# Neighbourhood attention: the value product with queries on the partitions, and the softmax division behind it

**Profile.** The page is one execution under the profiler, slowest core; times in us unless marked ns, Lnnn a source line. Parts: engine busy times, 40 slices in busy tenths (PEclk is TensorE's granted clock), DMA queues, the critical chain, the costliest instruction groups (busy, mean ns, idle before and its releaser), DMA issues.

```text
span 2145.6 us, 24861 instructions
## 1 busy us (share of the span) xinstructions
PE 1856.7 (87%) x9954; PEld 1102.5 (51%) x9954; DVE 725.3 (34%) x1172; ACT 444.2 (21%) x792; POOL 109.6 (5%) x150
## 2 busy tenths in 40 slices
PE   6999999999999699999999899999997666666664
PEld 3887766666777533333333388877885221112111
DVE  2263354654333512221222345467455100001001
ACT  2322233332222300000000342344333000000000
POOL 2070000000000000000000232000000000000000
PEclk9999999999999899999999999999998877869688
DMA  9423233344447479999999853354787899999996
GB/s 309 115 84 92 81 119 106 104 128 128 139 131 273 173 326 422 422 422 422 422 422 422 274 162 90 117 147 124 208 238 297 356 421 421 421 423 421 422 422 264
DMA packets 268871, 562.66 MB, mean 262 GB/s; under 512 B 11964, under 2 KB 208620, under 8 KB 219628
## 3 DMA queue, kind: packets, MB, share of 16 engines
q1 hardware_dynamic: 266412, 554.14, 68.6%
q0 software_dynamic: 1824, 5.12, 1.2%
q10 hardware_dynamic: 544, 2.10, 0.2%
HBM read 560.27 MB, written 1.05 MB: 262 GB/s over the span
## 4 chain that ended last, share of the span: by engine, by line
PE 69%; DMA 21%; DVE 5%; issue 2%; SPq 1%; ACT 1%; POOL 1%; POOLq 0%; DVEq 0%; ACTq 0%; PEldq 0%
PE PS L676 44%; PE PS L1100 17%; DMA arena<-in_moe_w 9%; DMA e_wr<-in_moe_w 6%; DMA nab<-in_moe_w 4%; PE PS L737 2%; PE PS L1051 2%; DMA ring<-in_w_mod 2%; PE PS L870 1%; PE PS L892 1%; SPq L654 1%; DVE wr L1521 1%; DVE arena L1567 0%; PE PS L1078 0%; PE PS L758 0%
## 5 line engine op out<-in xcount | busy, mean ns | idle before, releaser
L676 PE MATMUL PS<-hTr,wr 128*128 128x512 f32 (+1 forms) x2688 | 517.4, 349 | 5.2 <-DVE hTr L1555 5.2
L676 PEld LDWEIGHTS PS<-hTr,wr 128*128 128x128 f32 x2688 | 430.2, 191 | 73.2 <-issue 10.8
L1100 PE MATMUL PS<-arena 128*32 128x512 f32 (+1 forms) x960 | 307.8, 711 | 80.2 <-DMA nab<-in_moe_w 41.8
L1521 DVE TENSOR_TENSOR wr<-ring,wr 128x1024 fp32r<-128x1024 f32 x152 | 187.8, 1237 | 228.6 <-ACT wr L1166 228.4
L1166 ACT ACTIVATE wr<-ring 128x1024 fp32r<-128x1024 f32 x152 | 160.6, 1057 | 298.6 <-PE PS L676 281.8
L1100 PE MATMUL PS<-e_h,arena 128*64 128x512 f32 (+1 forms) x624 | 166.6, 705 | 49.5 <-DMA arena<-in_moe_w 43.7
L1100 PE MATMUL PS<-arena,e_h 128*64 128x512 f32 (+1 forms) x576 | 165.0, 683 | 39.6 <-DMA e_wr<-in_moe_w 20.6
L676 PE MATMUL PS<-wr,hTr 128*128 128x512 f32 x816 | 189.5, 393 | 4.1 <-DVE wr L1521 2.2
L1100 PEld LDWEIGHTS PS<-arena 128*32 128x32 f32 (+1 forms) x960 | 82.6, 140 | 209.2 <-issue 204.4
L676 PEld LDWEIGHTS PS<-wr,hTr 128*128 128x128 f32 x816 | 153.1, 189 | 38.1 <-DVE wr L1521 3.4
L1904 DVE TENSOR_TENSOR x<-x,PS 128x512 f32<-128x512 f32 x80 | 55.0, 687 | 244.9 <-PE PS L676 244.9
(11 more groups left out here) (172 smaller groups left out, 1883.1 us busy)
## 6 DMA issues: line engine op xcount, KB each, us to landing
arena<-in_moe_w SPq DMA_DIRECT2D x192, 1024.0 KB, 18.1
e_h<-in_moe_w SPq DMA_DIRECT2D x90, 1024.0 KB, 18.8
ring<-in_w_in SPq DMA_DIRECT2D x136, 512.0 KB, 4.5
e_wr<-in_moe_w SPq DMA_DIRECT2D x64, 1024.0 KB, 20.5
ring<-in_w_mod SPq DMA_DIRECT2D x96, 512.0 KB, 6.0
nab<-in_moe_w SPq DMA_DIRECT2D x32, 1024.0 KB, 22.2
ring<-in_w_br SPq DMA_DIRECT2D x64, 256.0 KB, 5.7
ring<-in_w_out SPq DMA_DIRECT2D x16, 512.0 KB, 4.0
```

Source lines behind the costliest of these rows:

```text
L676: return nc.tensor.matmul(o, a, b, start=first, stop=last)
L1100: ins = nc.tensor.matmul(PS[g * R:(g + 1) * R, bank + h, :], src[:, k, g * R:(g + 1) * R], space[:, kk * D + h * 512:kk * D + (h + 1) * 51 ...
L1521: nc.vector.tensor_tensor(wr[:, j % 2, 1, :], ring[:, slot, :], wr[:, j % 2, 0, :].bitcast(f32), ALU.subtract).then_inc(w_lo.sem, 1)
```

**Old kernel.**

| | before |
|---|---|
| time, median of 3 | 2147.45 us (2146.54 to 2148.15) |
| time of the profiled execution | 2147.45 us, span 2145.6 us |
| TensorE busy | 1856.7 us (87%) |
| VectorE busy | 725.3 us (34%) |
| ScalarE busy | 444.2 us (21%) |
| chain that ended last | PE 69%, DMA 21%, DVE 5%; line 892 1%, line 870 1% |

**Task.**

```python
def dense_attend(q, k, v, heads, dh):
    ...
    s = jnp.einsum('bqhd,bkhd->bhqk', qh, kh).astype(jnp.float32) * (dh ** -0.5)
    p = jax.nn.softmax(s, axis=-1).astype(v.dtype)
    return jnp.einsum('bhqk,bkhd->bqhd', p, vh).reshape(B, Q, heads * dh)

def na_latent(q, k, v, k_ctx, v_ctx, rpb):
    ...
    s = jnp.concatenate([s_loc.reshape(B, NA_HEADS, GRID_W, nloc), s_ctx], axis=-1)
    p = jax.nn.softmax(s, axis=-1).astype(v.dtype)
    p_loc = p[..., :nloc].reshape(B, NA_HEADS, GRID_W, kr, NA_WIN_C)
    p_ctx = p[..., nloc:]
    return jnp.einsum('bhqij,biqjhd->bqhd', p_loc, vwin) + jnp.einsum('bhqk,bkhd->bqhd', p_ctx, vc)
```

**Modification.** For na blocks the operands of the value product trade places: the transposed probabilities (128 keys x 128 queries) become the stationary operand and the values (128 keys x 64 channels) move, so bank 4 holds the result with queries on the partitions; the loop over the two heads is now outside that over the key tiles. VectorE no longer divides the na probabilities; it keeps the reciprocal sums of the group in `nar`, and multiplies bank 4 by them once per group into `on`. The na groups then take the same four transposes as the differential ones, and ScalarE stores from their bank. Differential blocks compute the same as before.

```diff
--- before.py
+++ after.py
@@ -179,7 +179,7 @@
     nb = len(blocks)
     units = []
     for i in range(attention_slots(l)):
-        if i >= 7 and (i - 7) % 4 == 0 and (i - 7) // 4 < nb // 8:
+        if i >= 7 and (i - 7) % 4 == 0 and (i - 7) // 4 < nb // 4:
             units.append(dict(kind="o", g=(i - 7) // 4, by="act", slot=i))
         if 0 <= i - 1 < nb:
             units.append(dict(kind="p", b=i - 1, a=0, by="act", slot=i))
@@ -348,6 +348,7 @@
         vst = small[:, 56:80].rearrange("p (a b) -> p a b", a=4)
         vmv = small[:, 80:88].rearrange("p (a b) -> p a b", a=4)
         vms, vrstd = small[:, 88:92], small[:, 92:96]
+        nar = small[:, 96:128].rearrange("p (a b) -> p a b", a=4)
         rmx, rsum, rinv = small[:, 128:132], small[:, 132:136], small[:, 136:140]
 
         p_t = work[:, 0:4, :].rearrange("p (a b) c -> p a b c", a=2)
@@ -880,18 +881,13 @@
                     mine = [u for u in tr if u["kind"] == "p" and u["b"] == b]
                     for u in mine:
                         pe.wait_ge(*own(u, at_act, at_dve).at(l, u["nth"]))
-                    c = slice(h * 128, (h + 1) * 128)
-                    for kt in range(nkt):
-                        keys = slice(kt * 128, (kt + 1) * 128)
-                        if kind == "diff":
-                            i = mm(PS[:, 4, c], at[:, mine[0]["t"] % 2, keys], region["dv"][:, m0 + kt, c],
-                                   kt == 0, kt == nkt - 1)
-                            continue
-                        for u in mine:
-                            f = h * 128 + u["a"] * 64
-                            i = nc.tensor.matmul(PS[64 * u["a"]:64 * u["a"] + 64, 4, c], region["nv"][:, m0 + kt, f:f + 64],
-                                                 at[:, u["t"] % 2, keys], start=(kt == 0), stop=(kt == nkt - 1),
-                                                 tile_position=(0, 64 * u["a"]))
+                    for u in mine:
+                        w = 128 // len(mine)
+                        c = h * 128 + u["a"] * w
+                        v = region["dv"] if kind == "diff" else region["nv"]
+                        for kt in range(nkt):
+                            i = mm(PS[:, 4, c:c + w], at[:, u["t"] % 2, kt * 128:(kt + 1) * 128],
+                                   v[:, m0 + kt, c:c + w], kt == 0, kt == nkt - 1)
                     i.then_inc(pv.sem, 1)
 
                 def turn_out(u):
@@ -1261,12 +1257,16 @@
 
                     for u in tr:
                         if u["slot"] == i_ and u["kind"] == "o":
-                            _, s, qt, _ = blocks[4 * u["g"]]
+                            kind, s, qt, _ = blocks[4 * u["g"]]
                             act.wait_ge(*tr_made.at(l, u["t"] + 1))
-                            act.wait_ge(*lam_ready.at(l, 1))
-                            nc.scalar.activation(region["dq"][:, :, s * T + qt * 128:s * T + (qt + 1) * 128],
-                                                 PS[:, 2 + u["t"] % 2, :].rearrange("p (a b) -> p a b", a=4),
-                                                 ACT.Copy, scale=subg).then_inc(at_act.sem, 1)
+                            dst = region["dq" if kind == "diff" else "nq"][:, :, s * T + qt * 128:s * T + (qt + 1) * 128]
+                            src = PS[:, 2 + u["t"] % 2, :].rearrange("p (a b) -> p a b", a=4)
+                            if kind == "diff":
+                                act.wait_ge(*lam_ready.at(l, 1))
+                                nc.scalar.activation(dst, src, ACT.Copy, scale=subg).then_inc(at_act.sem, 1)
+                            else:
+                                nc.scalar.activation(dst, src[:, :, ::-1],
+                                                     ACT.Copy).then_inc(at_act.sem, 1)
                     if i_ < nb:
                         kind, s, qt, h = blocks[i_]
                         nk = 2 * T if s == 0 else T
@@ -1296,12 +1296,6 @@
                         if g >= 1:
                             act.wait_ge(*tr_made.at(l, [u["t"] for u in tr if u["kind"] == "o" and u["g"] == g - 1][0] + 1))
                         nc.scalar.activation(on, PS[:, 4, :], ACT.Square).then_inc(o_square.sem, 1)
-                    elif (i_ - 5) % 4 == 0 and 0 <= g < NG[l]:
-                        _, s, qt, _ = blocks[4 * g]
-                        act.wait_ge(*pv.at(l, 4 * g + 4))
-                        nc.scalar.activation(region["nq"][:, :, s * T + qt * 128:s * T + (qt + 1) * 128],
-                                             PS[:, 4, :].rearrange("p (a b) -> p a b", a=4)[:, :, ::-1], ACT.Copy)\
-                            .then_inc(o_norm.sem, 1)
 
                 bc = [0]
                 done = MOD0 if l == 0 else 0
@@ -1320,7 +1314,6 @@
                     b, k = MERGE_ORDER[2 + t // 4], t % 4
                     act.wait_ge(*pv.at(l, nb))
                     act.wait_ge(*at_act.at(l, tr_n["act"]))
-                    act.wait_ge(*o_norm.at(l, NG[l]))
                     nc.scalar.activation(br_hi_of[b][:, k, 0:tok], branches[:, b, k, 0:tok], ACT.Copy)\
                         .then_inc(branch_hi.sem, 1)
 
@@ -1693,12 +1686,8 @@
                                                            scalar=r_[:, 1:2], in1=p_t[:, b % 2, 0, 0:nk],
                                                            op0=ALU.mult, op1=ALU.add).then_inc(probs.sem, 1)
                         else:
-                            r_ = rr[:, b % 2, 0:2]
-                            step(nc.vector.reciprocal(r_, rs[:, b % 2, :]))
-                            for a in range(2):
-                                ins = nc.vector.tensor_scalar(p_t[:, b % 2, a, 0:nk], p_t[:, b % 2, a, 0:nk], r_[:, a:a + 1],
-                                                              None, ALU.mult)
-                            ins.then_inc(probs.sem, 1)
+                            nc.vector.reciprocal(nar[:, (b // 4) % 4, 2 * h:2 * h + 2], rs[:, b % 2, :])\
+                                .then_inc(probs.sem, 1)
 
                 def attention(i_):
                     if i_ < nb:
@@ -1723,13 +1712,23 @@
                         nc.vector.tensor_copy(at[:, u["t"] % 2, 0:nkt * 128], PS[:, 2 + u["t"] % 2, 0:nkt * 128])\
                             .then_inc(at_dve.sem, 1)
                     g = (i_ - 5) // 4
-                    if (i_ - 5) % 4 == 0 and 0 <= g < NG[l] and blocks[4 * g][0] == "diff":
+                    if (i_ - 5) % 4 == 0 and 0 <= g < NG[l]:
+                        kind = blocks[4 * g][0]
+                        o_ = PS[:, 4, :]
                         if g >= 1:
                             t_o = [u["t"] for u in tr if u["kind"] == "o" and u["g"] == g - 1][0]
                             dve.wait_ge(*tr_made.at(l, t_o + 1))
-                        dve.wait_ge(*o_square.at(l, g + 1))
-                        nc.vector.reduce_sum(oss, on.rearrange("p (a b) -> p a b", a=4), axis=AX.X)\
-                            .then_inc(o_ss.sem, 1)
+                        if kind == "diff":
+                            dve.wait_ge(*o_square.at(l, g + 1))
+                            nc.vector.reduce_sum(oss, on.rearrange("p (a b) -> p a b", a=4), axis=AX.X)\
+                                .then_inc(o_ss.sem, 1)
+                        else:
+                            dve.wait_ge(*pv.at(l, 4 * g + 4))
+                            dve.wait_ge(*probs.at(l, 4 * g + 4))
+                            nc.vector.tensor_tensor(on.rearrange("p (a b) -> p a b", a=8),
+                                                    o_.rearrange("p (a b) -> p a b", a=8),
+                                                    nar[:, g % 4, :].unsqueeze(2).broadcast_to([128, 8, 64]), ALU.mult)\
+                                .then_inc(o_norm.sem, 1)
 
 
                 done = MOD0 if l == 0 else 0
```

**Effect.** The edit cost 0.77% of the run time.

| | before | after |
|---|---|---|
| median | 2147.8 us (2146.54 to 2149.34) | 2162.91 us (2161.03 to 2164.16) |
| ratio | 1 | 1.0077, 95% interval 1.0062 to 1.0091 |
| span of the profiled execution | 2145.6 us | 2163.4 us |

The account below looks back on a forecast made before the run. TensorE was taken to bound layer 0's na stretch. Value products adding 13 and 3.4 us and output transposes 3 us summed to 19 us, passed on less a little for waits: 2165 us, range 2154 to 2172.

Parts of the forecast that it names:

- TensorE sets the time there, so the VectorE and ScalarE work that goes is worth nothing.: Layer 0's na stretch: TensorE busy 109.29 of 110 us, VectorE 61, ScalarE 38; removed divisions and ScalarE copy credited nothing.
- A record goes from 54 to 110 ns, since loads of 128 columns follow each other at that distance and hide the movement.: na value products: 128-column loads follow each other every 100 to 113 ns, so 110 ns a record instead of about 54.
- Blocks: 16 us.: na value products: sixteen 512-key blocks, 1.02 to about 1.85 us, add 13 us; eight 256-key blocks add 3.4 us.
- Six times four output transposes: 3 us.: Output of six na groups: four more transposes each, 0.44 to 0.63 us together, adding 3 us.
- A little less for waits that hide it.: Behind the merge stage: everything waits for it, so 19 us passes on whole, less an unsized little for waits.
- The other side, that wide loads hide and the pace stays at 54 ns: na value products: only the transposes' cost remains, partly taken back, 2149 us; chances 0.03 faster, 0.08 within 0.2%.

**Why the prediction was right, and the piece that it missed.**

The main cause: the change makes each record of the na value product load 128 stationary columns instead of 64, and the load sets the pace of these small products, so a block of 512 keys takes 1.93 us of TensorE time instead of 1.02, in a stretch where TensorE is busy 90 of 90 us. With the stationary operand cut to 64 columns in the changed kernel, which leaves out half of the queries there, and nothing else altered, the block fell to 1.07 us and the kernel to 1.0017 of the time before (interval 1.0007 to 1.0027), against 1.0077 (1.0062 to 1.0091) for the change.

- *TensorE sets the time there, so the VectorE and ScalarE work that goes is worth nothing.* Right where the change acts. With the 48 divisions taken out of the kernel before, which is about 20 us of VectorE time, layer 1's na stretch stayed at 51.9 us, and 87 us of layer 0's changed by 0.1; the kernel took 0.9991 of its time (0.9982 to 1.0001), so up to 3.9 us over the whole are not excluded. In the changed kernel VectorE was busy 37.2 instead of 50.8 us in the same 90 us, and TensorE stayed full. ScalarE's work didn't go, its stores only moved (444.8 instead of 444.2 us busy).
- *A record goes from 54 to 110 ns, since loads of 128 columns follow each other at that distance and hide the movement.* Right as a mechanism, and close as a number. The loads followed each other every 111 ns. By the chain a block of 16 records took 1.93 us where about 1.85 was predicted, and one of 8 records 1.04 us where 1.0 was predicted; from the start of the product to that of the transposes behind it, 16 records took 1.83 us. The Trainium skill, in "TensorE: Matmul & The Clock Gate", section "LDWEIGHTS (loading the stationary operand)", gives a load as its number of columns divided by 1.2, in ns, an estimate of 107 ns for 128 columns; the trace agrees, with 111 ns. With twice the columns moving behind each load, 16 records took 0.05 us more. Branch projections, which move 512 columns in the same plain 32-bit floats, came every 0.43 us, an estimate of 54 ns for the 64 more columns of a record and 0.86 us for 16: the movement is hidden. With the loops in the old order the pieces were the same to 0.01 us: accumulation into the same columns isn't what costs.
- *Blocks: 16 us.* They cost 16 x 0.91 + 8 x 0.45 = 18.2 us. Putting the wide load into the kernel before, without the new output transposes and with the old divisions and stores, gave 1.009 (1.0069 to 1.011), a loss of the size of the whole change. There the two heads' products no longer run side by side, so the movement grew as well; that it is the load which costs rests on the kernel with half the stationary operand.
- *Six times four output transposes: 3 us.* A little high: 0.44 us each time, five times on the path, 2.2 us. The changed kernel with half the stationary operand keeps them, and was 1.5 to 5.8 us above the kernel before.
- *A little less for waits that hide it.* This step found only a small part: layer 1's last output transposes, 0.44 us, lie in a wait of 7.14 us for weights. Most of what was given back is in a piece that the prediction took as unchanged, the transposes of the probabilities behind the value products. By the chain eight took 0.88 instead of 1.02 us and four 0.44 instead of 0.59, behind 22 products 3.2 us.

So the sum was 19 us, less a little, and the pieces of the two traces give about 17, and 16.3 on the two stretches that hold the blocks; the medians differ by 15.1 us, the interval is 13.3 to 19.5. That the total came so near is in part luck: by the chain the blocks cost 2 us more than the 16 predicted, and 3.2 us came back that the prediction had not named. The other side, that wide loads hide and the pace stays at 54 ns, would have needed blocks of about 1.0 us; they took 1.93.

**What to carry to other kernels.**

For a matrix product whose operands can trade places, compare for each record the columns that are loaded with the columns that are moved; where the moved ones are fewer, as 64 behind 128 here, the load is the price, and halving the movement buys nothing (doubling it cost 0.05 us in 16 records). Ask too whether the old form ran two narrow products side by side: here a record came every 54 ns although 128 moved columns are about 107 ns, by an estimate from products with 512 that came every 0.43 us. Price it before trying, from products of the same trace that move next to nothing: four records with two moving columns gave 113 ns a load here, and 111 was measured. Work taken from an engine that is half idle, beside one that is full, is to be entered as zero in that stretch, even where it is 20 us.

**What the runs showed that was not expected.**

The transposes of the probabilities depend on what ran before them on TensorE. By the chain eight took 1.02 us behind a value product with 64 stationary columns, in the kernel before and in the changed kernel with half the stationary operand, and 0.87 to 0.88 us behind one with 128, in the four kernels that have it, with the same transposes in each; 0.14 to 0.15 us a block. The chain's edge between product and transposes is modelled, and by the starts of the products the transposes themselves differ by only 0.05 us (0.85 and 0.80), so most of the 0.14 us lies at the change from one to the other. The Trainium skill, in "TensorEngine Tiling (Array Packing)", section "Key Properties", says that a change of the tiling mode drains TensorE. The trace fits that, with 0.14 us, but no run here varied the tiling mode apart from the width, so this cause is not shown.
